# A mixture-of-experts block: residual by identity matmuls, last norm bank by bank, next gather between up and gate

### What does this kernel compute?

```python
def expert_block(args):
    xblk, e = args
    g = xblk @ w_gate[e] + b_gate[e]
    u = xblk @ w_up[e] + b_up[e]
    g = jnp.minimum(g, SWIGLU_LIMIT)
    u = jnp.clip(u, -SWIGLU_LIMIT, SWIGLU_LIMIT)
    a = g * jax.nn.sigmoid(SWIGLU_ALPHA * g) * (u + 1.0)
    return a @ w_down[e] + b_down[e]
...
    x = x + moe_ffn(h, ...)        # weighted sum over each token's experts
return rms_norm(x, g_final)
```

### What does the change do?

The set-up of the result banks in the first expert now also puts the residual in, by four matmuls with the identity. The set-up, the gather and the spread for the next expert come between up and gate, where they stood behind gate; the scatter stays behind gate. After the last scatter the four banks are handled one by one: ScalarE squares a bank, VectorE multiplies it with the gain, and each half of the tokens has its own mean, power, final multiply (one on ScalarE, one on VectorE) and store. GpSimd's choice of the next bias and ScalarE's copy for the spread move along.

```diff
@@ sync
-            sp.wait_ge(out_ready, 2)
-            sp.dma_start(out[0].rearrange("(t p) d -> p t d", p=P), normed[:, :, :]).then_inc(out_done, 16)
-            sp.wait_ge(out_done, 16)
+            for t in range(TT):
+                sp.wait_ge(out_ready[t], 1)
+                sp.dma_start(out[0, t * P:(t + 1) * P, :], normed[:, t, :]).then_inc(out_done, 16)
+            sp.wait_ge(out_done, 16 * TT)
@@ tensor: spread_down_bias
                 for t in range(TT):
                     for h in range(2):
-                        mm = pe.matmul(bank(2 * t + h), wT[:, t * P:(t + 1) * P], bdn[:, h * 512:(h + 1) * 512], start=True,
-                                       stop=False, skip_group_check=True)
-                mm.then_inc(scattered, 1)
+                        pe.matmul(bank(2 * t + h), ident, xres[:, t, h * 512:(h + 1) * 512], start=True, stop=False,
+                                  skip_group_check=True)
+                        pe.matmul(bank(2 * t + h), wT[:, t * P:(t + 1) * P], bdn[:, h * 512:(h + 1) * 512], start=False,
+                                  stop=False, skip_group_check=True).then_inc(scattered, 1)
@@ tensor: expert
                 wide(4, xe, c, 0, uses, 0)
-                wide(5, xe, c, RUNS, uses, 1)
                 if j is first_expert:
                     spread_down_bias()
                 else:
-                    scatter(j, j)
+                    pe.wait_ge(ysb_ready, j)
                 gather(j + 1)
                 spread_r(j + 1)
+                wide(5, xe, c, RUNS, uses, 1)
+                if j is not first_expert:
+                    scatter(j, j)
                 turn_act(j)
                 turn_weights(j)
@@ scalar
+                    copy_r(j + 1)
                     squash(j)
-                    copy_r(j + 1)
...
-            act_e.wait_ge(x2_ready, 1)
-            square_sums(48)
+            for b in range(2 * TT):
+                act_e.wait_ge(scattered, nov * 4 + (4 * NE + b + 1))
+                nc.scalar.activation(ysq[:, b, :], psum[:, b, :], ACT.Square, scale=D ** -0.5,
+                                     accum_out=small[:, 44 + b:45 + b]).then_inc(ssq_ready, 1)
+            act_e.wait_ge(rstd_ready, RSTD0 + 1)
+            act_e.wait_ge(x2g_ready, 2)
+            nc.scalar.activation(normed[:, 0, :], normed[:, 0, :], ACT.Copy, scale=small[:, 52:53]).then_inc(out_ready[0], 1)
@@ vector
-            dve.wait_ge(scattered, nov + (NE + 1))
-            for t in range(TT):
-                ins = v.tensor_tensor(xres[:, t, :], psum[:, 2 * t:2 * t + 2, :].rearrange("p h n -> p (h n)"), xres[:, t, :], ALU.add)
-            ins.then_inc(x2_ready, 1)
-            dve.wait_ge(ssq_ready, 2 + 2 * NKV + 2)
-            ms(48)
-            dve.wait_ge(rstd_ready, 3)
             dve.wait_ge(gfin_in, 16)
-            for t in range(TT):
-                v.scalar_tensor_tensor(normed[:, t, :], xres[:, t, :], small[:, 52 + t:53 + t], gbc[:, :], ALU.mult,
-                                       ALU.mult).then_inc(out_ready, 1)
+            def times_gain(b):
+                dve.wait_ge(ssq_ready, SSQ0 + b + 1)
+                t, at = b // 2, slice((b % 2) * 512, (b % 2 + 1) * 512)
+                v.tensor_tensor(normed[:, t, at], psum[:, b, :], gbc[:, at], ALU.mult).then_inc(x2g_ready, 1)
+            def mean_square(t):
+                dve.wait_ge(ssq_ready, SSQ0 + 2 * t + 2)
+                v.tensor_scalar(small[:, 48 + t:49 + t], small[:, 44 + 2 * t:45 + 2 * t], small[:, 45 + 2 * t:46 + 2 * t], EPS,
+                                ALU.add, ALU.add).then_inc(ms_ready, 1)
+            times_gain(0)
+            mean_square(0)
+            times_gain(1)
+            times_gain(2)
+            mean_square(1)
+            times_gain(3)
+            dve.wait_ge(rstd_ready, RSTD0 + 2)
+            dve.wait_ge(x2g_ready, 4)
+            v.tensor_scalar(normed[:, 1, :], normed[:, 1, :], small[:, 53:54], None, ALU.mult).then_inc(out_ready[1], 1)
@@ gpsimd: choose
-                pool.wait_ge(gathered, nth)
+                if nth is not None:
+                    pool.wait_ge(act_turned, nth)
...
-            rstd(3, 48)
+            for t in range(TT):
+                pool.wait_ge(ms_ready, RSTD0 + t + 1)
+                g.tensor_tensor(small[:, 52 + t:53 + t], small[:, 48 + t:49 + t], cst[:, C_COL + 1:C_COL + 2],
+                                ALU.pow).then_inc(rstd_ready, 1)
```

More of the change, by code:

```diff
@@ L58 @@
 UNROLL = 4
+SSQ0 = 2 + 2 * NKV
+RSTD0 = 2
 assert EP * UNROLL % RING == 0 and NE % UNROLL == 0
@@ L204, in hybrid_block @@
         ysb = work[:, 3584:4096]
+        ysq = work[:, 1024:3072].rearrange("p (b n) -> p b n", b=2 * TT)
         onehot = work[:, 4096:4352].rearrange("p (t k e) -> p t k e", t=TT, k=TOPK)
@@ L270, in hybrid_block @@
         bdn_in = sem("bdn_in")
-        gfin_in, x2_ready, out_ready, out_done = sem("gfin_in"), sem("x2_ready"), sem("out_ready"), sem("out_done")
+        gfin_in, x2g_ready, out_done = sem("gfin_in"), sem("x2g_ready"), sem("out_done")
+        out_ready = [sem(f"out_ready{t}") for t in range(TT)]
         def pieces(w):
@@ L361, in _ @@
                 with sp.Fori(0, nov) as j:
-                    sp.wait_ge(scattered, j + (NE + 1))
+                    sp.wait_ge(ysb_ready, j + NE)
                     e = sp.value_load(eid[0:1, bass.ds(j, 1)], min_val=0, max_val=NE - 1)
                     load_expert(e, 0, lambda r, s: None)
-            sp.wait_ge(out_ready, 2)
-            sp.dma_start(out[0].rearrange("(t p) d -> p t d", p=P), normed[:, :, :]).then_inc(out_done, 16)
-            sp.wait_ge(out_done, 16)
+            for t in range(TT):
+                sp.wait_ge(out_ready[t], 1)
+                sp.dma_start(out[0, t * P:(t + 1) * P, :], normed[:, t, :]).then_inc(out_done, 16)
+            sp.wait_ge(out_done, 16 * TT)
         @block.tensor
@@ L559, in scatter @@
                     for h in range(2):
-                        mm = pe.matmul(bank(2 * t + h), S[64 * h:64 * h + 64, t * P:(t + 1) * P],
-                                       ysb[64 * h:64 * h + 64, :], start=False, stop=False, skip_group_check=True,
-                                       tile_position=(64 * h, 0))
-                mm.then_inc(scattered, 1)
+                        pe.matmul(bank(2 * t + h), S[64 * h:64 * h + 64, t * P:(t + 1) * P],
+                                  ysb[64 * h:64 * h + 64, :], start=False, stop=False, skip_group_check=True,
+                                  tile_position=(64 * h, 0)).then_inc(scattered, 1)
             def turn_weights(j):
@@ L837, in _ @@
                     j = it * UNROLL + c
+                    copy_r(j + 1)
                     squash(j)
-                    copy_r(j + 1)
                     take_act(j)
                     take_y(it * (UNROLL * EP) + (c + 1) * EP)
+            act_e.wait_ge(ysb_ready, NE)
             act_e.wait_ge(nov_ready, 1)
@@ L1110, in take_weights, with take_xe @@
                 v.tensor_copy(S, psum[:, 4, 0:256]).then_inc(S_ready, 1)
-            def take_xe(nth):
-                dve.wait_ge(gathered, nth + 1)
+            def take_xe(nth, used=None):
                 dve.wait_ge(slot_r_ready, nth + 1)
+                if used is not None:
+                    dve.wait_ge(weights_used, used)
                 v.tensor_tensor(xe, psum[:, 6, :].rearrange("p (k c) -> p k c", k=KB),
@@ L1239, in choose @@
             def choose(e, nth):
-                pool.wait_ge(gathered, nth)
+                if nth is not None:
+                    pool.wait_ge(act_turned, nth)
                 g.tensor_copy(chosen[:, :], pick[:, bass.ds(e, 1)].broadcast_to([3 * NE, CW])).then_inc(picked, 1)
             pool.wait_ge(pick_ready, 1)
-            with pool.Fori(0, NE) as j:
-                choose(j, j + 1)
+            choose(0, None)
+            with pool.Fori(1, NE) as j:
+                choose(j, j)
             pool.wait_ge(nov_ready, 1)
@@ L1252, in _ @@
                     e = pool.value_load(eid[0:1, bass.ds(j, 1)], min_val=0, max_val=NE - 1)
-                    choose(e, j + (NE + 2))
-            rstd(3, 48)
+                    choose(e, j + NE)
+            for t in range(TT):
+                pool.wait_ge(ms_ready, RSTD0 + t + 1)
+                g.tensor_tensor(small[:, 52 + t:53 + t], small[:, 48 + t:49 + t], cst[:, C_COL + 1:C_COL + 2],
+                                ALU.pow).then_inc(rstd_ready, 1)
 _INS = ["x", "g_mix", "w_in", "b_in", "sinks", "w_conv", "w_attn_o", "w_conv_o", "w_out", "g_ffn", "w_router", "b_router",
```

### Where does the old version spend its time?

One profiled execution on the slowest core, in us unless ns is written; L12 is line 12 of the kernel. 1 busy time (PEld: TensorE's weight loads), 2 busy tenths in 40 slices (PEclk: granted clock), 3 DMA queues, 4 the chain that ended last, 5 costly groups with the idle time before them and its releaser, 6 DMA issues.

```text
span 1256.5 us, 17920 instructions
## 1 busy us (share of the span) xinstructions
PE 1118.8 (89%) x7396; PEld 583.4 (46%) x7396; DVE 364.1 (29%) x671; ACT 227.6 (18%) x400; POOL 130.5 (10%) x93
## 2 busy tenths in 40 slices
PE   4999999966899999999999898999999999998985
PEld 4899989966433334333333333333333333333332
DVE  2776866544321112211111111112121111111112
ACT  4565454433100100010010001000100010010001
POOL 3333443543000000000000000000000000000000
PEclk8999999987899999999999999999999999999998
DMA  7355446586799999999999999999999999999993
GB/s 252 101 167 166 134 134 184 176 317 235 323 379 427 428 428 427 428 428 428 429 428 428 428 429 429 428 428 429 429 428 429 428 428 430 427 429 429 427 428 134
DMA packets 70114, 448.06 MB, mean 357 GB/s; under 512 B 5257, under 2 KB 44389, under 8 KB 45509
## 3 DMA queue, kind: packets, MB, share of 16 engines
q1 hardware_dynamic: 68000, 445.40, 86.0%
q10 hardware_dynamic: 2085, 2.25, 0.6%
HBM read 446.59 MB, written 1.05 MB: 356 GB/s over the span
## 4 chain that ended last, share of the span: by engine, by line
PE 44%; DMA 42%; issue 7%; DVE 3%; ACT 2%; POOL 2%; POOLq 0%; DVEq 0%; SPq 0%; ACTq 0%
DMA ring<-in_w_gate 25%; PE psum L549 22%; DMA ring<-in_w_up 16%; PE psum L384 11%; PE psum L560 2%; PE psum L525 2%; PE psum L396 2%; POOL wL L1203 1%; DMA ring<-in_w_in 1%; ACT wH L690 1%; DVE work L870 1%; ACT work L821 1%; DVE wL L883 1%; PE psum L533 1%; PE psum L574 1%
## 5 line engine op out<-in xcount | busy, mean ns | idle before, releaser
L549 PE MATMUL psum<-ring,work 128*64 128x512 f32 x3072 | 688.8, 596 | 71.1 <-DMA ring<-in_w_gate 54.2
L549 PEld LDWEIGHTS psum<-ring,work 128*64 128x64 f32 x3072 | 211.9, 137 | 508.5 <-issue 373.4
L1099 DVE TENSOR_SCALAR work<-psum 128x512 f32<-128x512 f32 x32 | 22.1, 692 | 394.6 <-PE psum L549 394.6
L384 PE MATMUL psum<-hL,wH 128*128 128x256 f32 x400 | 117.5, 294 | 8.0 <-DVE hL L905 4.5
L384 PE MATMUL psum<-hH,wH 128*128 128x256 f32 x400 | 114.8, 287 | 0.0
L384 PE MATMUL psum<-hH,wL 128*128 128x256 f32 x400 | 114.8, 287 | 0.0
L830 ACT ACTIVATE work<-work 128x512 f32<-128x512 f32 x32 | 20.2, 630 | 506.3 <-DVE work L1101 506.3
L1203 POOL TENSOR_TENSOR wL<-ring,wH 128x1024 fp32r<-128x1024 f32 x38 | 95.9, 2526 | 152.9 <-ACT wH L690 152.9
L1101 DVE TENSOR_SCALAR work<-psum 128x512 f32<-128x512 f32 x32 | 22.1, 692 | 269.4 <-PE psum L549 269.4
L1242 POOL COPY chosen<-pick 96x64 bf16 x32 | 7.5, 233 | 882.8 <-PE psum L525 882.8
L883 DVE TENSOR_TENSOR wL<-ring,wH 128x1024 fp32r<-128x1024 f32 x38 | 72.0, 1894 | 63.8 <-ACT wH L690 63.8
(11 more groups left out here) (177 smaller groups left out, 902.0 us busy)
## 6 DMA issues: line engine op xcount, KB each, us to landing
ring<-in_w_up SPq DMA_DIRECT2D x64, 2048.0 KB, 31.4
ring<-in_w_gate SPq DMA_DIRECT2D x64, 2048.0 KB, 34.3
ring<-in_w_down SPq DMA_DIRECT2D x64, 2048.0 KB, 35.3
ring<-in_w_in SPq DMA_DIRECT2D x26, 1024.0 KB, 5.0
ring<-in_w_conv_o SPq DMA_DIRECT2D x4, 1024.0 KB, 6.1
ring<-in_w_attn_o SPq DMA_DIRECT2D x4, 1024.0 KB, 5.6
ring<-in_w_out SPq DMA_DIRECT2D x4, 1024.0 KB, 5.1
xres<-in_x SPq DMA_DIRECT2D x1, 1024.0 KB, 7.3
```

The source lines that it names most:

```text
L384: mm = pe.matmul(bank(b, m * T, T), w[:, par, m, k, :], x[:, k, :], start=(k == 0 and x is low), stop=(k == KB - 1 and w is wL))
L549: mm = pe.matmul(psum[64 * h:64 * h + 64, b, :], src[:, k, :], w[:, k2, h * 512:(h + 1) * 512], start=(bias_of is None and k == 0), stop=( ...
L1099: v.tensor_scalar(uc, psum[:, 4, :], LIMIT, -LIMIT, ALU.min, ALU.max)
```

### How fast was the old version?

| what | value |
|---|---|
| time, median of 3 runs | 1260.8 us (1257.42 to 1261.96) |
| profiled execution: its time, its span | 1258.28 us, 1256.5 us |
| PE busy, DMA mean rate over the span | 89%, 357 GB/s |
| DMA rate 380 to 400 us, and in nearly every slice after it | 427 GB/s, 427 to 430 GB/s |
| DMA rate 340 to 345 us, 345 to 350 us | 436 GB/s, 157 GB/s |
| DMA rate 1225 to 1230 us, 1230 to 1235 us, 1235 to 1240 us | 429, 200, 2 GB/s |
| first expert: up from 322.00 us, gate from 329.09 us, down from 345.23 us | |
| last expert, second gate run: starts when its transfer has come | 1225.43 us |
| last expert: scatter, gather, spread, turning of act and weights | 1.99, 1.57, 0.64, 0.68, 0.38 us |
| last expert: act ready (VectorE), turning starts, down starts | 1231.40, 1232.82, 1234.17 us |
| last down ends, copy of it to SBUF starts | 1241.30 us |
| ScalarE square of 128x1024; copy out of a bank of 128x512 | 1.06 us; 0.59 us |
| VectorE multiply with one operand in a bank, 128x512; power on GpSimd | 0.68 us; 0.69 us |

### What did the forecast say?

The prediction took the gapless weight stream at 427 to 430 GB/s, with TensorE waiting, as the bound. A start 5.9 us later against an end 6.2 us shorter gave 0.3 us gained: 1260.3 us, range 1256 to 1264.5.

### Faster or slower?

New time over old: 1.0023, so close to no change.

The changed kernel takes 1262.86 us (median of 20 runs, 1261.25 to 1264.65), the kernel before 1259.74 us (20 runs, 1256.74 to 1262.18). The ratio is 1.0023 with a 95% interval of 1.0016 to 1.0031: the change makes the kernel 2.0 to 3.9 us slower. The profiled execution after has a span of 1262.8 us, that of the kernel before 1256.5 us.

What follows compares the result with a forecast made beforehand.

Steps and rivals of the forecast that it cites:

- the loss of 5.9 us: First expert: the first down area comes free at about 354.8, not 348.93, delaying the weight stream 5.9 us to the end.
- gate some 11 us later: First expert: with set-up, gather and spread ahead of gate, its areas come free some 11 us later; stream dry 8 us.
- the way to slower: First expert: TensorE's granted clock falls under longer set-up and first gate; stream dry about 6 us more, 1266.5 us; chance 0.04.
- The second term: Last expert and end of the kernel: shorter path behind gate and after the last down, together 6.2 us gained.
- only 1.3 us are gained there: Last expert behind gate: gather and spread leave the path, but turning waits for the activation; 1.3 us gained.
- 6.8 were forecast: After the last down: no residual addition, work overlaps by banks; last half ready about 6.8 us after, where it was 10.8.
- The saving of about 1 us for a store of half the size: Final store: half the size behind the last half should save about 1 us of the 4.4.

### Why was the prediction wrong?

The prediction was that a later start of the weight stream (5.9 us) and a shorter end (6.2 us) would nearly cancel, at 1260.3 us. (The sum had a slip: 0.3 us off the 1260.8 us measured until then is 1260.5.) The kernel took 1262.86 us against 1259.74. The signs of both terms held; both sizes were off, in the same direction.

**The main cause of the measured outcome is the start of the weight stream.** With the set-up of the result banks, the gather and the spread ahead of gate in the first expert, TensorE gets to gate 11.38 us later, the areas that gate frees are asked for later, and the stream stands for some 7.5 us; the fifth request comes 31.04 us behind the first instead of 23.28. From the fifth request on the stream has no gap: to the last expert's second gate run it is 876.4 to 877.1 us in all six kernels that were traced, whatever the order inside an expert, so a late start is paid in full at the end. Putting that work of the first expert back behind gate, with ScalarE's order in that expert to match, brought 1257.03 us (0.9983 of the kernel before). Moving the four identity matmuls to the fourth expert besides, where the stream has requests waiting, brought 1253.21 us (0.9956, 0.9943 to 0.9969): the whole change without its late start is 5.95 us faster.

**Where the step failed: the loss of 5.9 us.** The prediction had gate some 11 us later (its terms add up to 11.2), and it was 11.38. That is partly luck: the eight matmuls of the set-up took 8.43 us, not 7.4, and gather and spread took 2.22 us up to gate's first matmul, not 3.0, at a granted clock of 1.00 where the trace before has 0.66. What was mis-sized is the end of this stretch: the first down was taken at full clock, and in the profiled execution it ran partly at half, 8.78 us instead of 7.09, at a granted clock of 0.66 between 355 and 360 us, behind a wait of 2.38 us for the activation. That is 1.69 us of the missing 1.86; the loss was 7.76. The prediction named the clock as the way to slower, but for set-up and gate and with small odds; the first down at the lower clock was not in the sum. Why the clock fell there is open. With the wait filled by other matmuls the down took 7.09 us, the fifth request came 1.70 us earlier, and the median was 1260.99 us; but with the identity matmuls left out the wait was as long (2.37 us) and the down took 7.09 us as well. Each of these is one traced execution, so how often the changed kernel pays the 1.69 us is not known.

**The second term, 6.2 us at the end, was 5.60 us.** That turning waits for the activation and so only 1.3 us are gained there held (1.29). The residual addition left the end and the squares, gain and power overlap: the output is ready 6.18 us behind the last down's copy, where 6.8 were forecast (10.74 before). The saving of about 1 us for a store of half the size did not come: from output ready to the end took 4.71 us, 4.46 before, and 4.1 to 4.5 in the four other kernels with two stores. No run shows a saving of that size, and this was the larger error of the term.

**What the sum leaves open.** 7.76 - 5.60 = 2.16 us, and by the two traces the stretch from the first request to the end is 2.07 us longer (932.92 against 930.85); the medians differ by 3.12, with an interval of 2.0 to 3.9. So of the 3.42 us between the 0.3 gained by forecast and the 3.12 lost, the traces give 1.86 to the start and 0.60 to the end, and some 1 us is left. By medians each of the five other kernels comes out 0.8 to 1.6 us worse against the kernel before than the two traces say, so the profiled execution of the kernel before may be a little longer behind its first request than most. A candidate is its granted clock of 0.66 in the first gather behind gate (340 to 345 us): with the same order, no identity matmuls in the set-up and full clock, as in the kernel with the identity matmuls in the fourth expert, the fifth request came after 21.81 us instead of 23.28. That difference of 1.47 us is of the size that is missing. It would mean that the loss of 5.9 us was also counted from a slow start of the kernel before; this is argued from one execution each, and not tested.

**What held.** The order inside the later experts cost nothing: between the fifth request and the last gate run the old order took 876.50 us and the new one 876.41.

### What carries over to other kernels?

When a stream of transfers sets the pace, look at where it starts to run without gaps: each request hangs on a buffer that the compute engine must first free, and work put ahead of such a release early on is paid one for one at the end, while the same work a few steps later, when requests are waiting, is free. Count a moved piece of work by what it holds back, not by its own length. And one trace fixes a stage of a few microseconds only as far as its clock is that of other executions: here the lower clock stood in different places, and moved the fifth request by 1.5 to 1.7 us, half the measured effect.

### What did the runs show of the hardware?

- TensorE's granted clock changed at different places in executions with the same code ahead of them. The first up took 7.04 us in the changed kernel, with the identity matmuls in the fourth expert and with the wait filled, but 9.02 us with the set-up put back and 9.11 us without the identity matmuls; in these two the granted clock stayed at 0.50 (1.2 GHz) until some 4 us into it. The Trainium skill, in "TensorE: Matmul & The Clock Gate", section "What's actually happening", says that the clock monitor is not in step with the kernel, so that the number of slow matmuls differs from run to run. These traces agree. Its fall moved as well: to 0.50 from 342 to 344 us in the kernel before, behind no stop of TensorE longer than 0.5 us since the start of up; to 0.50 from 356 to 359 us in the changed kernel, behind a stop of 2.38 us; and not at all behind the stop of 2.37 us in the kernel without the identity matmuls.
- Eight matmuls of 512 columns took longer in turns than by kinds. Identity and bias matmuls in turns took 8.43 us (334.05 to 342.48); the four bias matmuls alone took 3.63 us (336.90 to 340.53, before) and the four identity matmuls alone 3.54 us (423.92 to 427.46), together 7.17. Why is open; it was not tried apart.
- Half the bytes made a store little or no faster: 512 KB took 3.9 and 4.2 us from issue to landing in the changed kernel and 3.4 to 4.1 in the four others with two stores; 1024 KB took 4.0 in the one trace that has it. The two halves follow each other by 0.9 us in the changed kernel, and a half alone was not tried. The Trainium skill, in "DMA: Bandwidth & Descriptors", section "Anatomy of one DMA — SWDGE (gpsimd) path", fits the time of one transfer, there issued by GpSimd, by a fixed part of about 2 us and a part that grows with the bytes, and by that the half store should land over 1 us sooner (an estimate from that page). These traces, of stores issued by SyncE, do not show it.
